# Conformer and short-convolution block on 8 cores: order of the opening's half-weight products, plan of the side work, last tile in column quarters

### What is the reference?

```python
h = _layernorm(x) * (1.0 + scale1) + shift1        # scale, shift, gate = silu(c) @ w_ada + b_ada
a_val, a_gate, b_gb, b_gc, b_x, g_a, g_b = split(h @ w_in + b_in)
u = causal_depthwise_conv(a_val * sigmoid(a_gate), conv_a_w) + conv_a_b      # 31 taps
y_a = silu(_layernorm(u, ln_a_g, ln_a_b)) @ w_a_out + b_a_out
y_b = (b_gb * causal_depthwise_conv(b_gc * b_x, conv_b_w)) @ w_b_out         # 3 taps
merged = sigmoid(g_a) * y_a + sigmoid(g_b) * y_b
x = _layernorm(ALPHA * x + (1.0 + gate1) * (merged @ w_o + b_o), ln1_g, ln1_b)
h = _layernorm(x) * (1.0 + scale2) + shift2
f = square(relu(h @ w_up + b_up))
x = _layernorm(ALPHA * x + (1.0 + gate2) * (f @ w_down + b_down), ln2_g, ln2_b)
```

### What does the change do?

- Opening: chunk 1 is transposed and scaled before `half(2, 0)`, and `half(0, 1)`, `half(1, 1)` come ahead of `half(2, 0)`, `half(3, 0)`.
- Modulation: VectorE takes 3 of the 8 slices and ScalarE 5 (before 5 and 3), in two parts, one plan step apart.
- Long convolution: the first two weight tables `wt` are built by VectorE at steps 20 and 22 of the GLU products and not at the start of the next stage.
- Plan of the output projection: for the first batch the transposes of tiles 6 and 7 come a step later and modulation a step earlier; for the second batch the projections start at step 2 and stand 6.5 steps apart (before: 4 and 6), with other lags.
- Last tile: the second half of its columns is made as two groups of 256 columns in two banks, each with its own residual and statistics.

```diff
-    def modulate_tiles(hT, r_hT, t0, t1, sc, sh, rm):
-        for kc in range(KC):
+    def modulate_tiles(hT, r_hT, t0, t1, sc, sh, rm, part=None):
+        for kc in (range(KC) if part is None else ((5, 0, 6, 1, 2), (7, 3, 4))[part]):
...
-            if kc < 5:
+            if kc >= 5:
                 dve.op(lambda e: e.tensor_scalar(view, view, modT[:, sc + kc:sc + kc + 1], modT[:, sh + kc:sh + kc + 1], ALU.mult, ALU.add),
...
         half(1, 0, *w4)
         P1["trans"](5)
-        half(2, 0, *w4)
         P1["trans"](6)
         scale(1)
-        half(3, 0, *w4)
         ln0_part(7, 9)
         half(0, 1, *w4)
+        half(1, 1, *w4)
         P1["trans"](7)
-        half(1, 1, *w4)
+        half(2, 0, *w4)
         P1["trans"](8)
+        half(3, 0, *w4)
         scale(2)
...
+                    if n_ in (20, 22):
+                        build_wt((n_ - 20) // 2)
                     glu_side(n_)
...
-        build_wt(0)
-        build_wt(1)
...
+            t = NT - 1
+            e2(t - 1)
+            e3(t - 1)
...
+            for h in range(2):
+                bk, o_ = (t, 0)[h], 512 + h * 256
+                grp = PEGroup(pe, bank_res[bk])
+                for q_ in range(4):
+                    wd, rd = tl[q_][0], tl[q_][1]
+                    for kc in range(KC):
+                        fc = q_ * 8 + kc
+                        grp.mm(bank_ap[bk][:, 0:256], fT[:, fc, t * 128:(t + 1) * 128], wd[:, kc, h * 256:(h + 1) * 256],
+                               [r_fT[fc][t // 4]] + rd, last=(fc == FC - 1))
+                os_ = slice(o_, o_ + 256)
+                dve.op(lambda e: e.tensor_tensor(gt[h][:, 0:256], bank_ap[bk][:, 0:256], g2b[:, os_], ALU.mult),
+                       reads=[bank_res[bk], r_g2], writes=[r_gt[h]])
+                dve.op(lambda e: e.tensor_tensor(x1[t][:, os_], gt[h][:, 0:256], x1[t][:, os_], ALU.add), reads=[r_gt[h], rh[1]], writes=[rh[1]])
+                dve.op(lambda e: e.bn_stats(st3[:, 1 + h, :], x1[t][:, os_]), reads=[rh[1], sl["res"]], writes=[sl["res"]])
+            dve.op(lambda e: e.bn_aggr(sl["mv"], st3), reads=[sl["res"]], writes=[sl["res"]])
...
-            plan.add(min(9 * g + 14, 30), pp["mod"], g)
+            for part in range(2):
+                plan.add(min(9 * g + 14, 30) + part, pp["mod"], 2 * g + part)
...
-        p3_plan(pp, 2, 3, (1, 2, 4, 5, 7), 4)
-
-    def p3_plan(pp, first, step, lags, mlag):
+        p3_plan(pp, 2, 3, (1, 2, 4, 5, 7), 3, 1)
+
+    def p3_plan(pp, first, step, lags, mlag, late):
...
-            n = first + step * t
+            n = first + int(step * t)
...
-                plan.add(n + lag, pp[key], t)
+                plan.add(n + lag + (1 if key == "trans" and t >= 6 else 0) * late, pp[key], t)
             if t % 2 == 1 and t < 6:
-                plan.add(n + lags[4] + mlag, pp["mod"], t // 2)
+                for part in range(2):
+                    plan.add(n + lags[4] + mlag + part, pp["mod"], t - 1 + part)
...
-    p3_plan(H2[1], 4, 6, (2, 4, 7, 9, 13), 9)
+    p3_plan(H2[1], 2, 6.5, (2, 4, 7, 9, 11), 12, 0)
```

More of the change, by code:

```diff
@@ L661, in trans, with mod @@
             transpose_evac(xn[i % nxn], npart, r_xn[i % nxn], hT, r_hT[ri], dv, None if raw else (SC1, SH1, r_mod1), n_dve)
-        def mod(g):
-            modulate_tiles(hT, r_hT[1:], 3 * g, min(3 * g + 3, NT), SC1, SH1, r_mod1)
+        def mod(gp):
+            g, part = divmod(gp, 2)
+            modulate_tiles(hT, r_hT[1:], 3 * g, min(3 * g + 3, NT), SC1, SH1, r_mod1, part)
         return dict(hT=hT, r_hT=r_hT, load=load, stats=stats, root=root, norm=norm, trans=trans, mod=mod, n=len(tiles))
@@ L725, in trans, with mod @@
             dma_transpose(h2T[:, :, t * 128:(t + 1) * 128], h2n[t % 2], own("tr2_%d" % (t % 2)), [r_h2n[t % 2]], r_h2T[t])
-        def mod(i):
-            modulate_tiles(h2T, r_h2T, 2 * i, 2 * i + 2, SC2, SH2, r_mod2)
+        def mod(ip):
+            i, part = divmod(ip, 2)
+            modulate_tiles(h2T, r_h2T, 2 * i, 2 * i + 2, SC2, SH2, r_mod2, part)
         return dict(h2T=h2T, r_h2T=r_h2T, load=load, bias=bias, proj=proj, root1=root1, ln1=ln1, root2=root2, ln0=ln0, trans=trans, mod=mod, nx1=nx1)
@@ L969, in put_halo, with build_wt @@
                    reads=[r_halo[i]], writes=[x_ for y_ in rt for x_ in y_])
+        wt2, r_wt2 = [], []
+        def build_wt(q):
+            if q < 2:
+                wt2.append(sb(OFF_WT + q * 5120, [128, 4, LAGS, 128], BF16, "wt"))
+                r_wt2.append(newres("wt%d" % q, OFF_WT + q * 5120, 5120))
+            t = wt2[q % 2]
+            tab = wtab[:, q * 20:(q + 1) * 20, :].unsqueeze(2).broadcast_to([128, 20, GC, R])
+            msk = cmask[:, 0:128].rearrange("p (c q) -> p c q", q=R).unsqueeze(1).broadcast_to([128, 20, GC, R])
+            dve.op(lambda e: e.tensor_tensor(t.rearrange("p a m (c q) -> p (a m) c q", q=R), tab, msk, ALU.mult),
+                   reads=[r_wtab, r_cmask], writes=[r_wt2[q % 2]])
         def relay(j, c):
@@ L1020, in token_mix @@
         r_cb = [newres("cb%d" % q, OFF_CB + q * 2048, 2048) for q in range(16)]
-        wt2 = [sb(OFF_WT + i * 5120, [128, 4, LAGS, 128], BF16, "wt") for i in range(2)]
-        r_wt2 = [newres("wt%d" % i, OFF_WT + i * 5120, 5120) for i in range(2)]
         cbf = [sb(OFF_TMP + 6144 + i * 1024, [128, 512], BF16, "cbf") for i in range(4)]
@@ L1037, in flush_stats @@
                 del pend[0:2]
[L1039 to L1044, removed]
         def conv_chunk(q):
@@ L1358, in down @@
         for t in range(NT):
+            if last and t == NT - 1:
+                break
             for q_ in range(4 - nq):
@@ L1377, in down @@
         if last:
-            e2(NT - 1, True)
+            t = NT - 1
+            e2(t - 1)
+            e3(t - 1)
+            q4 = sb(OFF_TQ + 3584, [128, 24], F32, "q4")
+            st3 = q4[:, 0:18].rearrange("p (a b) -> p a b", a=3)
+            sl = dict(mv=q4[:, 18:20], sd=q4[:, 20:21], res=newres("q4", OFF_TQ + 3584, 96))
+            rh = [newres("x1h%d" % h, offs[t] + h * 2048, 2048) for h in range(2)]
+            dve.op(lambda e: e.tensor_copy(st3[:, 0, :], sl5[t]["st"][:, 0, :]), reads=[sl5[t]["res"]], writes=[sl["res"]])
+            for h in range(2):
[13 more added lines that the diff above has]
+            dve.op(lambda e: e.bn_aggr(sl["mv"], st3), reads=[sl["res"]], writes=[sl["res"]])
+            ln_sqrt(128, sl, eps2_t)
+            ln_recip(128, sl, nmr=False)
+            for h in range(2):
+                hs = slice(h * 512, (h + 1) * 512)
+                ln_affine_dve(x1[t][:, hs], 128, sl, rh[h], bc[:, hs], bc[:, 1024 + h * 512:1536 + h * 512])
+                out_events.append(sp.dma(drows(y, b, t)[:, hs], x1[t][:, hs], own("yh%d" % h), reads=[rh[h]]))
         else:
```

### What did one profiled run look like?

The page is one execution under the profiler, slowest core; times in us unless marked ns, Lnnn a source line. Parts: engine busy times, 40 slices in busy tenths (PEclk is TensorE's granted clock), DMA queues, the critical chain, the costliest instruction groups (busy, mean ns, idle before and its releaser), DMA issues.

```text
span 1152.3 us, 18934 instructions; the slowest of 8 cores (1146.9 to 1152.3 us)
## 1 busy us (share of the span) xinstructions
PE 1092.9 (95%) x6516; PEld 568.6 (49%) x6516; DVE 668.3 (58%) x1136; ACT 412.9 (36%) x708; POOL 176.2 (15%) x159
## 2 busy tenths in 40 slices
PE   1689999999999999999999999989999999999996
PEld 1366776444446667644444444434444444444443
DVE  4538766945643267587787767776122682220576
ACT  2335445842342234584344643335200043430000
POOL 4004011011001010111321021210330000004200
PEclk9999999999999999999999999999999999999999
DMA  9999999979779763497886677756965399755712
GB/s 186 180 139 129 146 144 128 198 160 145 93 99 167 109 118 46 62 182 152 137 152 110 139 138 136 142 99 131 228 89 74 55 177 245 109 74 80 103 63 84
DMA packets 171453, 148.36 MB, mean 129 GB/s; under 512 B 54960, under 2 KB 159808, under 8 KB 171104
## 3 DMA queue, kind: packets, MB, share of 16 engines
q0 software_dynamic: 106736, 87.73, 56.0%
q1 hardware_dynamic: 64624, 59.43, 20.5%
HBM read 203.22 MB, written 16.79 MB: 191 GB/s over the span
## 4 chain that ended last, share of the span: by engine, by line
PE 71%; DVE 12%; ACT 6%; issue 5%; DMA 4%; POOL 1%; DVEq 0%; SPq 0%; ACTq 0%; POOLq 0%
PE bank L161 70%; DMA wb<-w_in 4%; DVE slot L500 3%; ACT nb L1109 2%; DVE cbuf L1101 2%; DVE x L515 1%; DVE x L696 1%; DVE x L517 1%; ACT L1227 1%; DMA bstage<-bc 1%; DVE h2T L603 1%; ACT sg L1227 1%; ACT sg L1181 1%; DVE tb L1240 0%; DVE fT L1282 0%
## 5 line engine op out<-in xcount | busy, mean ns | idle before, releaser
L161 PE MATMUL bank<-hT,wb 128*128 128x512 bf16 (+4 forms) x2112 | 386.4, 336 | 2.5 <-ACT sg L1181 1.7
L161 PEld LDWEIGHTS bank<-hT,wb 128*128 128x128 bf16 x2112 | 203.2, 98 | 158.9 <-issue 12.8
L161 PE MATMUL bank<-h2T,wb 128*128 128x512 bf16 x1024 | 223.5, 379 | 5.1 <-DVE x L696 5.1
L161 PE MATMUL bank<-wb,fT 128*128 128x512 bf16 x960 | 208.7, 379 | 0.0
L161 PEld LDWEIGHTS bank<-h2T,wb 128*128 128x128 bf16 x1024 | 99.8, 98 | 126.3 <-issue 7.1
L161 PEld LDWEIGHTS bank<-wb,fT 128*128 128x128 bf16 x960 | 93.9, 98 | 113.3
L1280 ACT ACTIVATE rr<-bank,pvec 128x512 bf16<-128x512 f32 x128 | 85.1, 683 | 109.5 <-PE bank L161 106.3
L1282 DVE TENSOR_TENSOR fT<-rr 128x512 bf16<-128x512 bf16 x128 | 64.6, 525 | 91.1 <-ACT rr L1280 91.1
L505 ACT ACTIVATE slot<-slot,eps 128x1 f32<-128x1 f32 (+1 forms) x65 | 18.2, 292 | 274.5 <-DVE slot L502 261.0
L1300 DVE TENSOR_TENSOR gt<-bank,g2b 128x512 f32<-128x512 f32 x32 | 21.9, 683 | 119.2 <-PE bank L161 119.2
L138 POOL DMA_DIRECT2D wb<-w_in x40 | 36.7, 948 | 303.5 <-PE bank L161 303.3
(11 more groups left out here) (118 smaller groups left out, 1119.6 us busy)
## 6 DMA issues: line engine op xcount, KB each, us to landing
wb<-w_in POOLq DMA_DIRECT2D x16, 1024.0 KB, 13.4
wb<-w_up POOLq DMA_DIRECT2D x16, 1024.0 KB, 13.9
wb<-w_down POOLq DMA_DIRECT2D x15, 1024.0 KB, 10.8
wada<-w_ada POOLq DMA_DIRECT2D x12, 1024.0 KB, 19.9
wb<-w_in POOLq DMA_DIRECT2D x24, 512.0 KB, 10.8
xt<-xs SPq DMA_DIRECT2D x16, 512.0 KB, 9.1
x<-xs SPq DMA_DIRECT2D x16, 512.0 KB, 5.7
x1d<-x SPq DMA_DIRECT2D x16, 512.0 KB, 4.2
```

Source lines behind the costliest of these rows:

```text
L161: inst = pe.h.matmul(out, lhsT, rhs, start=self.first, stop=last)
```

### What were the times without the change?

| | |
|---|---|
| time, median of 3 (lowest to highest) | 1155.52 us (1155.02 to 1156.23) |
| profiled execution: time, span of slowest core | 1153.36 us, 1152.3 us |
| PE busy | 1092.9 us (95%) |
| DVE (VectorE) busy | 668.3 us (58%) |
| ACT (ScalarE) busy | 412.9 us (36%) |
| up products, 1024 matmuls of 512 columns | 223.5 us, so 1.75 us for a group of 8 |
| one modulation of a 128x256 slice: DVE L603, ACT L606 (median) | 346 ns, 600 ns |
| granted TensorE clock, all cores | 0.993 to 0.998 |

### What was expected?

TensorE, busy 95% of the span, was taken as the bound, so only closing its waits counts. Gains of 4.5 + 2.0 + 0.8 + 0.5 + 0.3 = 8.1 us gave 1147.5 us, range 1144.5 to 1152.5 us.

### Faster or slower?

The edit saved 0.55% of the run time.

The changed kernel takes 1149.55 us (median of 5 runs, 1148.49 to 1149.98). Its ratio to the kernel before is 0.9945, 95% interval 0.9933 to 0.9957: 6.4 us less, between 5.0 and 7.7. The profiled execution took 1149.98 us; that of before, 1153.36 us, was one of its shorter ones, so the two traces lie closer together than the two kernels.

What follows compares the result with a forecast made beforehand.

Steps and rivals of the forecast that it cites:

- The up stage of the first batch: First up-projection, second batch's output projection interleaved: wider spacing and fewer VectorE modulations return 4.5 of 5.1 us waiting for x.
- 0.9 us more room for VectorE per tile: Second batch's projections: 6.5 groups apart instead of 6, a group about 1.75 us, gives VectorE 0.9 us more per tile.
- The merge: First batch's last two transposes: moving them one step returns about 2.0 of 2.6 us that transposes wait for h2n.
- The first wt tables: Start of the long convolution: building wt early returns TensorE's 0.8 us wait for the first wt.
- The opening: New order removes waits of 1.89, 0.53 and 1.91 us, leaves 3.2 and about 0.9 us: gain 0.5 us.
- The last tile: Three 0.69 us operations halve, but the first quarter's work must fit VectorE's 0.88 us before the last bank: gain 0.3 us.

### Why was the prediction right in sum and wrong in its parts?

The forecast was 1147.5 us (1144.5 to 1152.5), faster; measured were 1149.55 us and a ratio of 0.9945 (0.9933 to 0.9957), 6.4 us less than before where 8.1 were forecast. The main cause of the gain is the work taken off VectorE: of the eight slices of a modulation it takes three and no longer five. With only this split changed, the kernel took 1151.69 us against 1154.5 beside it, ratio 0.9972 (0.9962 to 0.9983), or 3.2 us less; with the new plans of projection and modulation added, but the opening, the wt tables and the last tile as before, the ratio was 0.9966 (0.9953 to 0.9978). That the sum came near is in part luck: two of its five terms failed, and the other three gave more than forecast.

- **The up stage of the first batch, forecast 4.5 us, measured 1.6 (144.7 to 143.1, mean of the cores).** The forecast: TensorE waits 5.1 us for VectorE's additions to x there, and wider spacing of the second batch's output projections, with fewer modulations, returns nearly all of it. Those waits did go, but the diff also moves the second batch's transposes from 13 to 11 steps behind their projection. This is the step that failed: the prediction put the cost of that at nothing. In the changed kernel VectorE reaches the reciprocal for tile 6 at 785.11 us, the normalised rows h2n follow on ScalarE, and the transpose waits 2.54 us. On six of the cores the granted clock then fell (0.79 in 787 to 795 us on the slowest, 0.79 to 0.87 right behind the wait on the other five), and the stage took 143.3 to 143.5 us; on the two where it stayed at 1.00, with the same wait, 141.85: some 1.7 us for the clock. With the 13 steps put back and everything else of the change kept, the stage took 139.0 us on all cores and the kernel 1145.32 us. So spacing and split together are worth 5.7 us of the stage, and 4 us of it were given back by the two steps. Which part of the spacing acts stays open. The forecast reckoned with 0.9 us more room for VectorE per tile (and took the two spared modulations per slice, where they are spared once per pair of tiles); the traces also show VectorE's multiplies held beside GpSimd's additions for 13.3 us with the old spacing and 7.5 us with the new one, which the prediction did not have, and no run parts the two.
- **The merge, forecast 2.0 us, measured 2.6 (131.3 to 128.7).** On the six cores whose clock did not fall before, it is 2.0 to 2.2; the rest of the mean is a lower clock on the other two. The size was near, the cause was wrong. The prediction credited the later step of the first batch's last two transposes. With these transposes at their old step the merge took 129.0 us, and their wait for h2n was 0.20 us: the step is worth 0.4 us. What made h2n late was VectorE's order: five modulations (2.30 us) stood ahead of the reciprocal that h2n needs. The split alone brought the merge to 129.9 us; the modulation's two parts and its earlier step brought the rest. The rule behind it is in the Trainium skill, "TensorE: Matmul & The Clock Gate", section "Architectural detail: the array is 16× 32×32, not 1× 128×128": VectorE and ScalarE take their queues strictly in order. The trace agrees: the reciprocal started at 660.56 us, as the modulations ended.
- **The first wt tables, forecast 0.8 us, measured 1.1** (33.3 to 32.3 us from the first product with hT to the first with wt; 32.5 to 31.3 on cores whose clock stayed at 1.00). TensorE's wait for wt is gone; with the tables built at their old place and the plans kept it was back at 0.9 us.
- **The opening, forecast a gain of 0.5 us, measured none and perhaps a loss.** The forecast: three waits of TensorE (1.89, 0.53 and 1.91 us) give way to two of about 0.9 and 3.2 us. The waits came as forecast, 1.05 and 3.20 us; but by their lengths alone, on its own numbers, the gain is 0.2 us and not 0.5. The step that failed: it counted waits at their length alone. With the three waits spread out, the granted clock stayed at 1.00 on seven of eight cores (mean of 45 to 62 us); with two gathered ones it fell on all eight, to 0.80 to 0.90 in that stretch. With the old order put back, the ratio was the same (0.9946), while the opening took 35.7 us and not 36.1, with cores spread from 32.7 to 38.2 us over all kernels. The sign is not settled by the times; the forecast gain does not show.
- **The last tile, forecast 0.3 us, measured 0.4** (8.73 to 8.37 us from the last matmul to the end). As forecast, the first quarter's work does not fit ahead of the last bank: it queues behind tile 6's normalisation, and VectorE sets the pace. Its operations of 0.69 us became 0.41 to 0.43 us, not half.

The stages' differences sum to 5.2 us (1.6 + 2.6 + 1.1 + 0.4 less 0.5), inside the measured 5.0 to 7.7 and 2.9 us short of the forecast 8.1: 2.9 us are missing in the up stage and 1.0 in the opening, and merge, wt and last tile gave 1.0 more than forecast.

### What carries over to other kernels?

When work is re-planned in steps, price every distance that the new plan changes, not only the ones that it is about: the time from the last operation that makes an operand to the product that takes it must cover the backlog of the engines between, and two steps less here cost 4 us of the stage. Before moving a consumer later, look at what stands ahead of its producer on the same engine; taking two of five small operations off VectorE (merge 131.3 to 129.9 us) did more than moving the transposes (0.4 us). A wait on TensorE is worth its own length plus what the clock does behind it: gathering the opening's three waits into two lowered the clock on 32 of 32 cores, where the three did on 7 of 32. And look at what else runs at the same time: an operation whose duration jumps may be held by another engine's, and a new plan moves such meetings too.

### What did the runs show of the hardware that was not expected?

The same wait can cost different amounts on different cores. In the changed kernel core 7 waits as long as core 1, but its 48 products take 10.52 us in place of 11.91 (PE's timeline of core 7):

```profile
785.29 0.61 PE L531 MATMUL bank<-ident,h2n 128*128 128x128 bf16 x8 [2.55 <-ACT h2n L718]
785.74 10.52 PE L161 MATMUL bank<-h2T,wb 128*128 128x512 bf16 x48
```

The granted clock of the stretch 787 to 795 us, on core 1 and on core 7 (the number after the busy times):

```profile
787.00:795.00 8.00, 7.88 (x35) 3.76 (x36) 6.58 (x13) 5.29 (x11) 0.00 (x0) 0.79 0.29 96
```

```profile
787.00:795.00 8.00, 8.00 (x38) 3.63 (x37) 6.58 (x15) 4.68 (x10) 0.87 (x1) 1.00 0.49 146
```

A mean of 0.79 is a stretch partly at 1.2 and partly at 2.4 GHz. The Trainium skill, "TensorE: Matmul & The Clock Gate", Part 1, says that the clock is throttled by default and that activity releases it. Core 1, whose clock fell behind a wait in which TensorE did nothing, agrees; on core 7 a wait as long did not lower it.

A multiply of VectorE can be held by GpSimd. On core 7 of the kernel before, 123 of the 128 multiplies that make fT took 0.42 to 0.43 us. The five that met one of GpSimd's additions of the bias to x took 4.56, 2.17, 3.00, 2.70 and 3.01 us, 13.3 us more than five free ones, and each of them ended about 0.3 us after an addition did, as if held until then. With the change four meet on core 1, for 1.53, 2.97, 3.65 and 1.09 us: 7.5 us more. VectorE and GpSimd on core 5 of the kernel before:

```profile
759.50 2.96 DVE L1282 TENSOR_TENSOR fT<-rr 128x512 bf16<-128x512 bf16 x1 [0.48 <-ACT rr L1280]
```

```profile
760.03 2.14 POOL L685 TENSOR_TENSOR x<-x,bob 128x1024 f32<-128x1024 f32 x1
```

The same multiply and addition on core 0, where they do not meet:

```profile
757.71 0.42 DVE L1282 TENSOR_TENSOR fT<-rr 128x512 bf16<-128x512 bf16 x1 [0.48 <-ACT rr L1280]
```

```profile
758.96 2.14 POOL L685 TENSOR_TENSOR x<-x,bob 128x1024 f32<-128x1024 f32 x1
```

This seems to decide whether a fallen clock costs anything there. In the kernel before, the first wait for x was 2.30 to 2.31 us on all cores, and the clock fell behind it on cores 0, 2, 4 and 5. On core 0 (first line) the 16 products after it took 5.18 us; on core 5 (the others) 5.30 us:

```profile
754.02 5.18 PE L161 MATMUL bank<-h2T,wb 128*128 128x512 bf16 x16 [2.31 <-DVE x L696]
```

```profile
755.81 5.30 PE L161 MATMUL bank<-h2T,wb 128*128 128x512 bf16 x16 [2.30 <-DVE x L696]
771.88 3.61 PE L161 MATMUL bank<-h2T,wb 128*128 128x512 bf16 x16 [0.41 <-DVE x L696]
787.05 5.34 PE L161 MATMUL bank<-h2T,wb 128*128 128x512 bf16 x24 [1.19 <-DVE x L696]
```

On cores 0, 2 and 4 this multiply came free of the addition, no further wait for x came, and the up stage took 143.4 us. On core 5 the two met, two more waits came, and the stage took 145.9 us. On the four cores whose clock stayed at 1.00 they met too, and it took 145.4 us. So the stage was short where multiply and addition missed each other, and not wherever the clock fell; no run changed the addition alone.
